# FoX and MoBA attention in a two-block transformer: probabilities divided on GpSimd, values stationary, output left turned

## The diff under test

GpSimd (POOL) now multiplies the probabilities by the reciprocals of their sums, in place, in two halves of two heads, and the transposes wait for it. With the values as the stationary operand (64 columns) and the turned probabilities moving, two heads go to the two halves of the partitions, and the result comes out by feature; DVE copies it into the place of the queries. So the eight transposes of each layer ahead of the output projection are gone, and ACT and DVE split two 128x512 halves from SBUF instead of four 128x256 tiles from PSUM. The order of calls is changed on all four engines.

```diff
@@ -1712,30 +1712,76 @@
                      self.at_dve(key, "shift"))
 
     def pe_at_probs(self, l, fox, qt):
-        self.pe_probs(self.akey(l, fox, qt), 4, qt + 1, self.aSB[fox, qt], (2, 3), self.at_pe, self.at_act, self.at_dve)
+
+        pe, key, nkt = self.nc.tensor, self.akey(l, fox, qt), qt + 1
+        for g in range(nkt):
+            pe.wait_ge(*self.at_pool(key, "normal", g if qt else 1))
+            for n in range(4):
+                h, k = (4 * g + n) // nkt, (4 * g + n) % nkt
+                ins = pe.transpose(self.bank(2 + g)[:, n * P:(n + 1) * P], self.aSB[fox, qt][:, h, k * P:(k + 1) * P],
+                                   self.c("ident"))
+            self.at_pe.mark(ins, key, "probs", g)
 
     def act_at_probs(self, l, fox, qt):
         self.act_probs(self.akey(l, fox, qt), 4 * (qt + 1), self.aPT[fox, qt], (2, 3), self.at_pe, self.at_act)
 
+    def dve_at_recip(self, l, fox, qt):
+        self.dve_recip(self.akey(l, fox, qt), 4, self.SM[:, 48:52], self.at_act, self.at_dve)
+
+    def pool_at_probs(self, l, fox, qt):
+        pool, key = self.nc.gpsimd, self.akey(l, fox, qt)
+        pool.wait_ge(*self.at_dve(key, "recip"))
+        for g in range(2):
+            part, whole = self.aSB[fox, qt][:, 2 * g:2 * g + 2, :], self.SM[:, 48 + 2 * g:50 + 2 * g].unsqueeze(2)
+            self.at_pool.mark(pool.tensor_tensor(part, part, whole.to_broadcast([P, 2, P * (qt + 1)]), ALU.mult),
+                              key, "normal", g)
+
     def dve_at_probs(self, l, fox, qt):
-        key = self.akey(l, fox, qt)
-        self.dve_recip(key, 4, self.SM[:, 48:52], self.at_act, self.at_dve)
-        self.dve_probs(key, 4 * (qt + 1), self.aPT[fox, qt], (2, 3), self.at_pe, self.at_dve)
+        self.dve_probs(self.akey(l, fox, qt), 4 * (qt + 1), self.aPT[fox, qt], (2, 3), self.at_pe, self.at_dve)
 
     def pe_at_values(self, l, fox, qt):
-        off = ZV + self.aq(fox)
+        pe, key, off, nkt = self.nc.tensor, self.akey(l, fox, qt), ZV + self.aq(fox), qt + 1
         before = {(True, 0): self.rw_act("exp -cum", l, 1), (True, 1): self.at_dve(("fox", l, 0), "out"),
                   (False, 0): self.at_dve(("moba", l, 0), "masked", 1)}
         if (fox, qt) in before:
-            self.nc.tensor.wait_ge(*before[fox, qt])
-        self.pe_values(self.akey(l, fox, qt), 4, HD, qt + 1, self.aPT[fox, qt],
-                       lambda h, k: self.Z[:, k, off + h * HD:off + (h + 1) * HD], self.vbank(fox, qt), self.at_pe, self.at_act,
-                       self.at_dve)
+            pe.wait_ge(*before[fox, qt])
+        for i in range(2):
+            if 2 * i * nkt % 4 == 0:
+                g = 2 * i * nkt // 4
+                pe.wait_ge(*(self.at_dve if g % 2 else self.at_act)(key, "moved", g))
+            for k in range(nkt):
+                for odd in range(2):
+                    h, po = 2 * i + odd, HD * odd
+                    n = h * nkt + k
+                    ins = pe.matmul(self.bank(self.vbank(fox, qt))[po:po + HD, i * P:(i + 1) * P],
+                                    self.Z[:, k, off + h * HD:off + (h + 1) * HD], self.aPT[fox, qt][:, n * P:(n + 1) * P],
+                                    start=k == 0, stop=k == nkt - 1, skip_group_check=True)
+        self.at_pe.mark(ins, key, "values")
+
+    def at_out(self, fox):
+
+        o = ZQ + self.aq(fox)
+        return self.Z[:, :, o:o + S]
 
     def dve_at_values(self, l, fox, qt):
-        off = ZQ + self.aq(fox)
-        self.dve_values(self.akey(l, fox, qt), 4, HD, self.Z[:, qt, off:off + 256], self.SM[:, 48:52], self.vbank(fox, qt),
-                        self.at_pe, self.at_dve)
+        dve, key = self.nc.vector, self.akey(l, fox, qt)
+        dve.wait_ge(*self.at_pe(key, "values"))
+        self.at_dve.mark(dve.tensor_copy(self.at_out(fox)[:, :, qt * P:(qt + 1) * P],
+                                         self.bank(self.vbank(fox, qt), S).rearrange("p (i c) -> p i c", i=2)), key, "out")
+
+    def act_wo_a(self, l, half):
+        act = self.nc.scalar
+        act.wait_ge(*self.at_dve(("moba", l, 1), "out"))
+        act.wait_ge(*self.unit_used(self.unit(l, "kv") + 7))
+        self.turned_hi.mark(act.activation(self.AHI[:, 2 * half:2 * half + 2, :], self.at_out(half == 0), ACT.Copy),
+                            ("wo_a", l), half)
+
+    def dve_wo_a(self, l, half):
+        dve = self.nc.vector
+        dve.wait_ge(*self.turned_hi(("wo_a", l), half))
+        self.turned_lo.mark(dve.tensor_tensor(self.ALO[:, 2 * half:2 * half + 2, :], self.at_out(half == 0),
+                                              self.AHI[:, 2 * half:2 * half + 2, :].bitcast(F32), ALU.subtract),
+                            ("wo_a", l), half)
 
 
 
@@ -2086,23 +2132,11 @@
     def pe_wo_a(self, l, h, u):
 
         pe = self.nc.tensor
-        pe.wait_ge(*self.turned_lo(("wo_a", l), 2 * u + 1))
+        pe.wait_ge(*self.turned_lo(("wo_a", l), u))
         if u == 0:
-            pe.wait_ge(*(self.turned_lo(("wo_a", l), 3) if h else self.kv_act(("kt", l, 1))))
+            pe.wait_ge(*(self.kv_act("v", l, 1) if h else self.kv_act(("kt", l, 1))))
         self.pe_unit([(self.bank(2 * h + t), kk, 2 * u + kk, t, u == 0 and kk == 0) for kk in range(2) for t in range(NT)],
                      self.AHI, self.ALO)
-
-    def pe_wo_a_turn(self, l, k0):
-        pe = self.nc.tensor
-        if k0 == 0:
-            pe.wait_ge(*self.kv_act("v", l, 1))
-        for k in range(k0, k0 + 2):
-            if k >= 2:
-                pe.wait_ge(*self.turned_lo(("wo_a", l), k - 2))
-            for t in range(NT):
-                ins = pe.transpose(self.bank(2 + k % 2)[:, t * P:(t + 1) * P], self.Z[:, t, ZQ + k * P:ZQ + (k + 1) * P],
-                                   self.c("ident"))
-            self.turned.mark(ins, ("wo_a", l), k)
 
     def pe_mix(self, l):
         pe = self.nc.tensor
@@ -2137,18 +2171,18 @@
         self.pe_rw_cols(l, 0, (4, 5))
         self.pe_rw_cols(l, 1, (4, 5))
         self.pe_rw_length(l)
+        self.pe_rw_cols(l, 2, (4, 5))
         self.pe_at_probs(l, True, 0)
+        self.pe_rw_cols(l, 3, (4, 5))
         self.pe_at_values(l, True, 0)
         self.pe_at_scores(l, True, 1)
-        self.pe_rw_cols(l, 2, (4, 5))
-        self.pe_rw_cols(l, 3, (4, 5))
         self.pe_mo_turn(l, 0)
-        self.pe_at_probs(l, True, 1)
         pe.wait_ge(*self.rw_dve("square sum", l, 1))
         self.pe_rw_cols(l, 0, (0, 1))
+        self.pe_rw_cols(l, 1, (0, 1))
+        self.pe_at_probs(l, True, 1)
+        self.pe_mo_turn(l, 1)
         self.pe_at_values(l, True, 1)
-        self.pe_mo_turn(l, 1)
-        self.pe_rw_cols(l, 1, (0, 1))
         self.pe_at_scores(l, False, 0)
         self.pe_rw_cols(l, 2, (0, 1))
         self.pe_rw_cols(l, 3, (0, 1))
@@ -2160,11 +2194,11 @@
         self.pe_kv(l, 0, 0)
         self.pe_rw_products(l, 1, (0, 1, 2, 3))
         self.pe_kv(l, 0, 1)
-        self.pe_at_probs(l, False, 1)
         self.pe_rw_by_token(l, "v", self.VT, (5, 7), [self.rw_dve("mixed", "v", l, 3), self.rw_dve("masked", l, 1, 1),
                                                       self.rw_dve("masked", l, 1, 3)])
+        self.pe_at_probs(l, False, 1)
+        self.pe_kv(l, 0, 2)
         self.pe_at_values(l, False, 1)
-        self.pe_kv(l, 0, 2)
         self.pe_rw_level(l, 1)
         self.pe_rw_level(l, 2)
         self.pe_rw_by_token(l, "b", self.E3, (5, 7), [self.rw_act("by token", "v", l, 1), self.rw_dve("b end", l)])
@@ -2197,9 +2231,7 @@
         self.pe_kv_keys(l, 1)
         self.pe_rw_rhs(l, 1, 1)
         self.pe_rw_early(l, 1, 1)
-        self.pe_wo_a_turn(l, 0)
         self.pe_rw_u(l, 1, 1)
-        self.pe_wo_a_turn(l, 2)
         self.pe_rw_state(l, 1, 1)
         for h in range(2):
             self.pe_wo_a(l, h, 0)
@@ -2253,16 +2285,16 @@
         self.act_rw_keys(l)
         self.act_at_exp(l, True, 0)
         self.act_split(2)
+        self.act_rw_length(l)
         self.act_at_probs(l, True, 0)
-        self.act_rw_length(l)
+        self.act_split(1)
+        self.act_mo_turn(l, 0)
         self.act_at_exp(l, True, 1)
         self.act_split(1)
-        self.act_mo_turn(l, 0)
         self.act_at_probs(l, True, 1)
+        self.act_mo_turn(l, 1)
         self.act_rw_mix(l, "r", self.RT, PV_OMR)
         self.act_split(2)
-        self.act_mo_turn(l, 1)
-        self.act_split(1)
         self.act_at_exp(l, False, 0)
         self.act_split(1)
         self.act_at_probs(l, False, 0)
@@ -2272,9 +2304,9 @@
         self.act_rw_bonus(l)
         self.act_mem(l, 2)
         self.act_at_exp(l, False, 1)
+        self.act_rw_by_token(l, "v", self.VAL, (5, 7))
         self.act_at_probs(l, False, 1)
         self.act_split(1)
-        self.act_rw_by_token(l, "v", self.VAL, (5, 7))
         self.act_rw_level(l, 1)
         self.act_split(1)
         self.act_rw_level(l, 2)
@@ -2303,9 +2335,9 @@
         self.act_kv_keys(l, 0)
         self.act_kv_keys(l, 1)
         self.act_rw_chunk_rhs(l, 1, 1)
```

(32 more changed lines are left out.)

## What the kernel has to compute

```python
def forgetting_attention(q, k, v, log_f):        # FoX
    ...
        s = jnp.einsum('bhqd,bhkd->bhqk', q_i, k).astype(jnp.float32) * scale
        s = s + c_i[..., None] - c[:, :, None, :]
        ...
        s = jnp.where(k_pos[None, :] <= q_pos[:, None], s, -jnp.inf)
        p = jax.nn.softmax(s, axis=-1).astype(v.dtype)
        return jnp.einsum('bhqk,bhkd->bhqd', p, v)
...
def moba_mixer(z, cos, sin, q_gain, k_gain):     # with 256 tokens one block: causal softmax attention
    q, k, v = jnp.split(z, [MOBA_WIDTH, 2 * MOBA_WIDTH], axis=-1)
    q = apply_partial_rope(rms_norm(split_heads(q, MOBA_HEADS), q_gain), cos, sin)
    k = apply_partial_rope(rms_norm(split_heads(k, MOBA_HEADS), k_gain), cos, sin)
    v = split_heads(v, MOBA_HEADS)
    return merge_heads(moba_attention(q, k, v))
...
    for l in range(DEPTH):
        ...
        y = jnp.concatenate([y_fox, y_rwkv, y_moba], axis=-1) @ mix_w_out[l]
        x = x + y.astype(x.dtype)
```

## Where the time went without the edit

| | before |
|---|---|
| time, median of 3 (lowest to highest) | 1806.1 us (1806.1 to 1806.24) |
| the profiled execution: its time, its span | 1804.95 us, 1803.6 us |
| PE busy | 1776.8 us, 99% |
| weight loads (PEld) | 1486.8 us, 82% |
| DVE busy | 1148.2 us, 64% |
| ACT busy | 944.1 us, 52% |
| POOL (GpSimd) busy | 106.6 us, 6% |
| chain that ended last | PE 89%, DVE 5%, ACT 3% |
| low part of a unit on DVE, 128x1024 | 1225 ns each, 545 of them |
| stretch 236 to 300 us (layer 0, attention): PE, DVE, ACT, POOL busy | 62.57, 55.00, 42.58, 4.44 of 64 us |
| stretch 300 to 390 us: PE, DVE, ACT, POOL busy | 88.13, 64.39, 38.71, 24.26 of 90 us |
| granted clock of PE in those stretches | 1.00 |

### One profiled run, no edit

The page is one execution under the profiler, slowest core; times in us unless marked ns, Lnnn a source line. Parts: engine busy times, 40 slices in busy tenths (PEclk is TensorE's granted clock), DMA queues, the critical chain, the costliest instruction groups (busy, mean ns, idle before and its releaser), DMA issues.

```text
span 1803.6 us, 26510 instructions
## 1 busy us (share of the span) xinstructions
PE 1776.8 (99%) x10850; PEld 1486.8 (82%) x10850; DVE 1148.2 (64%) x1581; ACT 944.1 (52%) x1429; POOL 106.6 (6%) x78
## 2 busy tenths in 40 slices
PE   9999999999999999999999999999999999999999
PEld 6888788878888888887888878888888888888887
DVE  5554589576555565555786755555696557696556
ACT  6454675345544454446653455444646554656553
POOL 0100010141000000000002210000000000000000
DMA  8755542223555567554421437555454456555453
GB/s 289 276 187 187 164 152 83 72 94 129 187 187 187 175 198 241 195 173 166 141 84 60 128 113 227 189 188 173 165 181 152 163 188 193 175 175 164 156 190 133
DMA packets 84344, 301.14 MB, mean 167 GB/s; under 512 B 9728, under 2 KB 10880, under 8 KB 83712
## 3 DMA queue, kind: packets, MB, share of 16 engines
q1 hardware_dynamic: 80192, 289.44, 48.7%
q10 hardware_dynamic: 3712, 8.56, 1.4%
q0 software_dynamic: 320, 1.45, 0.3%
HBM read 298.36 MB, written 1.05 MB: 166 GB/s over the span
## 4 chain that ended last, share of the span: by engine, by line
PE 89%; DVE 5%; ACT 3%; issue 1%; DMA 1%; SPq 0%; DVEq 0%; ACTq 0%
PE ps L396 25%; PE ps L398 25%; PE ps L397 25%; DVE wlo L376 2%; PE ps L619 1%; PE ps L1261 1%; PE ps L868 1%; PE ps L417 1%; PE ps L419 1%; PE ps L418 1%; ACT whi L335 1%; PE ps L1249 1%; DMA raw<-stream 1%; PE ps L2653 1%; PE ps L456 1%
## 5 line engine op out<-in xcount | busy, mean ns | idle before, releaser
L376 DVE TENSOR_TENSOR wlo<-raw,whi 128x1024 fp32r<-128x1024 f32 (+1 forms) x545 | 663.6, 1225 | 374.4 <-ACT whi L335 372.9
L335 ACT ACTIVATE whi<-raw 128x1024 fp32r<-128x1024 f32 (+1 forms) x545 | 570.9, 1053 | 457.1 <-PE ps L398 425.8
L396 PE MATMUL ps<-whi,a_hi 128*128 128x512 f32 x1680 | 667.7, 397 | 7.0 <-DVE a_lo L1991 2.0
L398 PE MATMUL ps<-whi,a_lo 128*128 128x512 f32 x1680 | 655.4, 390 | 0.0
L397 PE MATMUL ps<-wlo,a_hi 128*128 128x512 f32 x1680 | 654.3, 389 | 0.0
L396 PEld LDWEIGHTS ps<-whi,a_hi 128*128 128x128 f32 x1680 | 315.6, 188 | 75.8 <-issue 3.6
L398 PEld LDWEIGHTS ps<-whi,a_lo 128*128 128x128 f32 x1680 | 315.4, 188 | 67.5
L397 PEld LDWEIGHTS ps<-wlo,a_hi 128*128 128x128 f32 x1680 | 315.9, 188 | 61.6
L396 PE MATMUL ps<-whi,h_hi 128*128 128x512 f32 x336 | 131.6, 392 | 0.0
L398 PE MATMUL ps<-whi,h_lo 128*128 128x512 f32 x336 | 130.8, 389 | 0.0
L397 PE MATMUL ps<-wlo,h_hi 128*128 128x512 f32 x336 | 130.8, 389 | 0.0
(11 more groups left out here) (326 smaller groups left out, 1642.1 us busy)
## 6 DMA issues: line engine op xcount, KB each, us to landing
raw<-stream SPq DMA_DIRECT2D x545, 512.0 KB, 3.4
arena<-rows ACTq DMA_DIRECT2D x2, 1026.0 KB, 14.8
arena<-mem_turned ACTq DMA_DIRECT2D x2, 1024.0 KB, 9.3
arena<-lora ACTq DMA_DIRECT2D x2, 768.0 KB, 6.3
arena<-x_turned SPq DMA_DIRECT2D x4, 256.0 KB, 6.0
x_res<-x SPq DMA_DIRECT2D x2, 512.0 KB, 9.1
arena<-mem ACTq DMA_DIRECT2D x1, 1024.0 KB, 12.8
arena<-rows ACTq DMA_DIRECT2D x2, 512.0 KB, 5.1
```

The source lines that it names most:

```text
L335: self.split_hi.mark(act.activation(self.weights(self.whi, u), self.weights(self.raw, u), ACT.Copy), u)
L376: self.split_lo.mark(dve.tensor_tensor(self.weights(self.wlo, u), self.weights(self.raw, u), self.weights(self.whi, u).bitcast(F32), ALU.s ...
L396: pe.matmul(out, a_h, hi, start=start, stop=False, skip_group_check=True)
L398: last = pe.matmul(out, a_l, hi, start=False, stop=True, skip_group_check=True)
```

## A guess before measuring

PE was taken to bound the stretch: -5.5 us of work removed and +9.8 us of new idle time gave +4.3 us a layer, +8.6 us in two, less 2.7 us: 1812 us, range 1801 to 1818.

## On the chip

Slower: a run takes 1.4% more time than it did.

The changed kernel takes 1832.44 us (1832.42 to 1833.24 in three runs) against 1806.1 us: a ratio of 1.0143, with a 95% interval of 1.0128 to 1.0158. It is slower by 26.3 us, outside the range of 1801 to 1818 us.

The account below looks back on a forecast made before the run.

Parts of the forecast that it names:

- MoBA's first block: PE ahead of the transposes: reciprocal 8 us after the scores, then POOL, against 5.8 us of PE work; 3.5 us idle.
- FoX's second block: PE ahead of the transposes: 3.5 us idle for the reciprocal and first POOL half, 1 us more for second half and move.
- The direction: Whole kernel: slower, chance 0.6; within 0.2%, chance 0.2; faster, chance 0.2.
- waits of 9.8 us a layer: New PE idle time before the transposes at three attention blocks, as the transposes need the reciprocal and then POOL: +9.8 us.
- MoBA's second block: PE ahead of the transposes: reciprocal 8.7 us after the scores, as PE arrives, then two POOL halves; 1.8 us idle.
- The sum: Each layer: -5.5 us of PE time removed and +9.8 us of new idle time, together +4.3 us.
- The missing turn: Ahead of the output projection: eight transposes and their 1.27 us wait go, a shorter copy wait comes; 1.9 us saved a layer.
- The value products: 64-column stationaries in two array halves may overlap, estimated 0.06 us a record; four products save about 2.6 us a layer.
- 2.7 us were taken off: From the two-layer sum, because a stall lets the other engines get ahead and shortens the next one.
- short waits around them: PE's short waits around the value products: removed, giving 1 us more a layer.
- The forecast: Whole kernel: +8.6 us in two layers, less 2.7 us, giving 1812 us.

## Afterwards

### Why the prediction was wrong

**The main cause of the 26.3 us.** Before the change DVE divided the result behind the products, so no transpose waited for a reciprocal. Now the probabilities are divided on GpSimd before PE may transpose them, behind a reciprocal that stands late in DVE's queue, and the new order of calls makes it later still for MoBA's first block and leaves PE's own queue to wait there. PE waits 4.27 and 2.11 us in each layer for GpSimd, and 4.71 us in front of MoBA's first turn, which needs the RWKV keys from DVE; the wait for GpSimd at FoX's second block is hidden behind that one. After each of the three the granted clock was at half (1.2 GHz) for 3.1 to 4.4 us of work. Each part was undone alone: without GpSimd's division, and so without the transposes' wait for the reciprocal, the kernel took 1818.9 us (ratio to before 1.0069), with the old order of calls and the division 1821.1 us (1.0076), with both undone 1805.4 us (0.9993, interval 0.9983 to 1.0002). So the division costs 13.5 to 15.7 us and the order 11.4 to 13.6 us (by the ratios 13.4 to 15.0 and 12.1 to 13.7 us), and what remains of the change neither costs nor gives anything that was measured.

**The direction and the size of the waits were right, one of them in part by luck.** The prediction added up waits of 9.8 us a layer; 11.1 us were measured. For FoX's second block it said 3.5 us and 1 us more, for the reciprocal and GpSimd, with MoBA's first turn counted as work that PE could do meanwhile. In the kernel as changed that turn itself waits 4.71 us, for DVE's keys, which no step of the prediction has. That its 4.71 us come near the 4.5 us foretold is luck; with the turn put back behind the units the wait that was meant appeared as 3.28 + 0.34 us, and the kernel took the same 1832.0 us. For MoBA's first block it said 3.5 us; 4.27 us were measured, 0.8 us more, as the two GpSimd halves of 128x256 took 2.07 us there, and 1.18 us at FoX's first block. For MoBA's second block it said 1.8 us and 2.11 us were measured.

**The step that failed is a term that was missing: the clock.** The sum counted an idle microsecond on PE as one lost. In the profiled execution of the kernel before no wait of PE in this stage was longer than 1.27 us and the clock was 1.00 throughout (other executions of it had a mean clock down to 0.997 and took up to 1810.1 us). In the changed kernel it fell to 0.50 four times a layer, and in the first layer PE worked at half clock for 3.98, 3.1, 3.35 and 3.4 us after the waits: half of that, 6.9 us a layer, is lost. Filling the waits with transposes that nothing reads kept the clock at 1.00 in the profiled execution and took 10.1 us off (1822.3 us) although the waits kept their length. The Trainium skill describes this in "TensorE: Matmul & The Clock Gate", section "HAM oscillation — how this bites in real kernels": waits between bursts of matmuls halve the clock for the next burst. By that rule the trace agrees: 21 records passed in 4 us after the wait, 36 with the wait filled. The section's example has waits for DMA of some 3 to 5 us; here one of 2.11 us was followed by half clock too.

**The missing turn was taken as -1.9 us a layer.** It did save that up to the last state update, which started 1.9 us sooner, measured from where PE stood ahead of the turns (1.82 against 3.71 us). But the turn also kept PE busy while ScalarE and VectorE worked. Without it PE waits 0.67 us for ScalarE's copy and 1.20 us for the split, and then runs the first 3.4 us of the projection at half clock, 1.7 us. Net about +1 us a layer by the time the projection is done: the sign of this term was wrong in the changed kernel. Without the half clock it is -0.6 us, and the clock did not always fall: these two waits stand in both layers of six of the kernels measured here, and in three of the twelve places it stayed at 1.00.

**The value products were sized well.** They were taken as -2.6 us a layer, measured from start to next start -2.2 us (0.59 for 1.01 us, 1.02 for 1.73, 0.64 for 1.04, 1.02 for 1.70).

**2.7 us were taken off because a stall would let the other engines get ahead and shorten the next one.** Nothing of this is seen in the traces. Every engine has a fixed order, and the chain from scores to reciprocal starts with PE's own scores, so DVE only waits longer (4.04 us in front of its move of the probabilities).

In one layer: -2.2 for the products, -1.3 for short waits around them, -0.6 for the turn after its new waits, +11.1 for waits and +6.9 for the clock make +13.9 us; the point where the second turn of the projection starts moved from 391.44 to 405.16, 13.7 us. The two layers moved the end by 27.5 us (spans of 1803.6 and 1831.1 us). The forecast had +5.9 us. Of the 21.6 us between, the clock is 13.8 us; the deduction of 2.7 us, the waits (2.6) and the missing turn apart from its half clock (2.6) make nearly all the rest.

Not settled: how the loss of the new order would divide among its single moves. Only the place of MoBA's first turn was tried by itself; it changed nothing with GpSimd in the chain and took 6.0 us off without it. Nor were the value products and the missing turn tried apart from each other; only together are they shown to come to nothing. And when the clock falls is open, as told below.

### What to carry to other kernels

On a kernel that keeps PE busy 99% of the time, a new step between a product and its transposes must be done before PE has finished the work that stands between them. Count it from the product to the end of the new step, with all that stands ahead in the queues of the engines between, and not from the new step's own duration: at MoBA's first block GpSimd's 2 us mattered less than the 8 us of DVE's queue ahead of it. Price each PE wait of about 2 us or more as the wait plus some 1.6 us or more for the half clock that is likely to follow, and expect that share to differ from one execution to the next. And before taking small work away from PE, see what it covers: with the eight transposes gone, PE waited for the copies of two other engines that they had covered.

### What the runs showed of the hardware that was not expected

The granted clock fell to half after a single wait of 2.11 us, and also at the output projection, where no wait was longer than 1.24 us (another of 0.67 us stood 2.3 us before it, with small 64x64 products in between). In the changed kernel it returned to 1.00 after 3.1 to 4.4 us of work each time. In the profiled execution of the kernel with the filled waits, whose longest wait in the stage was 0.61 us, it never fell.

A wait is not a sure sign of it, though. Over the profiled executions of the changed kernel and its variants without filled waits, the clock fell at 18 of the 21 waits of 2 us or more in this stage. It stayed at 1.00 after one of 2.12 us (MoBA's turn put back, first layer), one of 2.08 us (old order with the division, second layer) and one of 2.88 us (division left out, second layer), while the same wait in the other layer was followed by half clock. And it fell without such a wait: with MoBA's turn put back it was at half from 347 us on for 6.8 us, and with the division left out from 344 us on for 3.8 us, each time after more than 25 us in which PE had no wait longer than 0.21 us. What decides it is not shown by these runs.

A GpSimd multiplication of 128x256 with a broadcast operand took 0.59 us while VectorE was waiting for PE (268.05), and 1.03 us while VectorE ran a 128x1024 subtraction of two SBUF operands (301.95, VectorE's row at 301.79). The Trainium skill says in "GPSIMD Engine Reference", section "Specifications", that GpSimd's SBUF interfaces are shared with VectorE and contend with instructions that have two SBUF inputs. By that rule the trace agrees in these two places, and in a third: beside a VectorE operation with one operand in PSUM the two halves of 128x512 took 2.04 us (286.71), beside one with two in SBUF 2.92 us (318.93). No run here varied it alone.

Products with fp32 stationary operands of 128x64, alternating between the two halves of the output partitions, let 16 records (two for each product) with 128 moving columns pass in 1.02 us, 0.064 us a record, against 0.11 us for 128x128 stationaries with 64 moving columns.
